# One modulation chunk of a two-block transformer kernel, loaded through the weight ring of a later mixer

## The chip, the cores and the metric

The kernel runs on one core of a Trainium2 chip. The metric is the device time of one execution in microseconds (us); of several runs the median is taken. The engines are named PE (TensorE; PEld is its weight load), DVE (VectorE), ACT (ScalarE), POOL (GpSimd) and SP (SyncE, which here only issues DMAs).

## What is computed

The input x has 256 rows of 1024 columns, all float32. Two blocks of two layers each run one after the other. A layer of the first block has a feed-forward, an attention mixer and a second feed-forward; a layer of the second block has a mixer of retention and pooling, and a feed-forward. Each of them is modulated by a conditioning vector c. Cut to what matters here, a layer of the second block is

```python
mod = silu(c) @ w_ada[l] + b_ada[l]
sh1, sc1, g1, sh2, sc2, g2 = split(mod, 6)
h = rmsnorm(x, norm1[l]) * (1 + sc1) + sh1
proj = h @ w_in[l]                      # 1024 x 5632: q, k, v, gate, pool input, two branch gates
...                                     # retention, pooling, merge
x = x + g1 * (merged @ w_out[l])
h2 = rmsnorm(x, norm2[l]) * (1 + sc2) + sh2
gate, up = split(h2 @ w_ffn_in[l], 2)
x = x + g2 * ((silu(gate) * up) @ w_ffn_out[l])
```

A layer of the first block has nine such modulation vectors. One vector of 1024 values is called a chunk; there are 2 x 9 + 2 x 6 = 30. A chunk is a product of one row with a 1024 x 1024 matrix: 4 MB of weights are read for one vector.

## The kernel before

**Phases.** The ten phases run one after another. In this text F0 to F5 are the six feed-forwards, M1a and M1b the attention mixers, M2a and M2b the mixers of the second block. The order is F0, M1a, F1, F2, M1b, F3, M2a, F4, M2b, F5. All weights are cut into units of 128 x 1024 floats (512 KB). A feed-forward has 66 units (11 steps of four gate/up units and two down units), M2a and M2b have 66 too: eleven strips of four units for the input projection (strips 0 to 10), then the output products.

**The ring.** SP loads units in pairs into six slots of `weights_raw` (`RING`), always in program order; a pair is issued once the two units that held its slots are used (`lo_done`). ACT rounds each unit to `weights_hi` (`hi_static`, line 693), DVE takes the rest into `weights_lo` (`lo_static`, line 1152, which counts `lo_done`), and PE makes three products for each block (lines 1826 to 1828, hi x hi, lo x hi, hi x lo). `weights_hi` and `weights_lo` have seven slots (`PARTS`): the hi part of unit n waits until PE has counted unit n - 7 as done (`mm_done`).

**The chunks.** The first two are made on PE before F0. The others are spread over the feed-forwards by `MOD_CHUNKS`: F0 makes six, F1, F2 and F3 five each, F4 six (23 to 28), F5 one (29). POOL issues their loads (line 432) into a ring of four slots in the arena. DVE adds each unit, times one value of silu(c), to `mod_acc` (`mod_unit`, line 1170 for the first of a chunk, line 1173 for the others). In a phase with six chunks the eighth unit of each chunk is left to PE (`on_pe`). When a chunk is complete, PE sums `mod_acc` over the partitions (`mod_sum`, line 1893) and DVE stores the vector (`mod_store`, lines 1184 to 1188). POOL also sends the gate of the phase to DRAM and back in between (`gate_bcast`, after the 22nd load).

**Mixer M2b.** DVE goes through the strips: it takes the four lo parts of strip s, then copies what it has to copy of strip s-1. Between strips 3 and 5 it copies transposed queries and keys (line 1745), and after strip 7's lo parts it makes the first retention scores (`probs`, lines 1723 and 1724), for which PE waits. PE's order is strips 0 to 3, two turns (line 2295), the first half of strip 4, two more turns, the rest of strips 4 and 5, three units of strip 6, two score products (line 2304), the fourth unit, the value products (line 2312) with the other scores, strips 7 to 9, transposes (line 1928), strip 10, more transposes.

Of the kernel before, what the change touches and what calls it, by code (L numbers as in the profile page):

```python
# [18 lines left out]
F32 = mybir.dt.float32  # L19
# [56 lines left out]
MOD_CHUNKS = [(2, 8), (8, 13), (13, 18), (18, 23), (23, 29), (29, 30)]  # L76
# [4 lines left out]

def on_pe(m):

    if m < MOD_FIRST_UNITS:
        return True
    c0, c1 = next(c for c in MOD_CHUNKS if 8 * c[0] <= m < 8 * c[1])
    return m % 8 == 7 and c1 - c0 > 5


def taken(m):  # L90

    return sum(not on_pe(i) for i in range(m))
# [141 lines left out]
def build(nc, A, out):  # L234
    with ExitStack() as ctx:
# [113 lines left out]

        n = RING  # L350
        phases = []
        for blk in range(2):
            for l in range(DEPTH):
# [8 lines left out]
                else:  # L362
                    phases.append(("mid2", n, dict(l=l, g=V_N1 + 8 * l, mod=m0)))
                    n += UNITS_MID2
# [24 lines left out]
        def sum_bank(chunk):  # L389
            return 2 + chunk if chunk < MOD_CHUNKS[0][0] else MB  # L390
# [28 lines left out]

        def mod_load(eng, m):  # L420

            name, layer, col = mod_source(m // 8)
            k, was = m % 8, m - MOD_RING
# [24 lines left out]
        def mod_wait(eng, m):  # L448

            same = [i for i in range(m + 1) if mod_sem(i) == mod_sem(m)]  # L450
# [6 lines left out]
        def _(sp):  # L457
# [39 lines left out]
            for kind, n0, a in phases:  # L497
# [47 lines left out]
                else:  # L545
                    l = a["l"]
                    for s in range(11):
                        strip_pairs(n0 + 4 * s, A["w_in_2"][l], KD, 512 * s, 512)
                    for k in range(0, KD, 2):
                        if k == 4:  # L550

                            nn = n0 + 48
# [5 lines left out]
                        nn = n0 + 44 + k + (2 if k >= 4 else 0)  # L558
                        rows_pair(nn, A["w_ret_o_2"][l], P * k)
                    for k in range(0, 4, 2):  # L560
                        nn = n0 + 54 + k
                        rows_pair(nn, A["w_pool_o_2"][l], P * k)
                    for k in range(0, KD, 2):
                        nn = n0 + 58 + k
# [114 lines left out]
        def _(act):  # L679
# [8 lines left out]
            def hi_static(n, width):  # L688
# [4 lines left out]
                nc.scalar.activation(whi[:, n % PARTS, 0:width], raw[:, slot, 0:width], ACT.Copy).then_inc(S("hi_done"), 1)  # L693
# [155 lines left out]
            for kind, n0, a in phases:  # L849
# [202 lines left out]
                else:  # L1052
                    m = mid2_n[0]
                    l = a["l"]
                    mid2_n[0] += 1

                    def strip(s):
                        act.wait_ge(S("mm_done"), n0 + 4 * s + 4)
# [15 lines left out]
                    def split_strip(s):  # L1074
                        for u in range(4):
                            hi_static(n0 + 4 * s + u, SLOT)
# [15 lines left out]
                    for u in range(32, 34):  # L1092
                        hi_static(n0 + u, SLOT)
# [7 lines left out]
                    for u in range(34, 36):  # L1101
                        hi_static(n0 + u, SLOT)
# [8 lines left out]
                    for g in range(2):  # L1111
                        act.wait_ge(S("pool_ready"), 2 * m + g + 1)
                        nc.scalar.activation(pool_parts(whi, n0 + 48, g), bank[6 + g][:, :], ACT.Copy)\
                            .then_inc(S("phi_done"), 1)
                    hi_static(n0 + 48, 256)
                    hi_static(n0 + 49, 256)
                    for u in range(50, 54):
                        hi_static(n0 + u, SLOT)
                    split_groups(4, vec[:, V_PS + 4 * l:V_PS + 4 * l + 4], products=n0 + 49)
                    for u in range(54, 62):  # L1120
                        hi_static(n0 + u, SLOT)
# [1367 lines left out]
```

## Time and profile before

| | |
|---|---|
| median of three runs | 1846.24 us (1843.24 to 1847.56) |
| profiled execution, its own time | 1844.28 us |
| its span, first to last instruction | 1842.5 us |
| mean granted TensorE clock, share of full speed | 0.995 |
| busy: PE, DVE, ACT, POOL | 97%, 73%, 50%, 9% of the span |
| HBM | 436.80 MB read, 238 GB/s over the span |

How to read it: PE's busy share says little, since matmuls are pipelined and overlap in the records. What a phase loses shows in the difference between two phases with the same products, and in what PE waits for there. In a wait, the first number is the sum in us, the second how often, the third the longest. In a row of the chain or of a timeline, the first number is the start in us from the span's beginning, the second the duration.

### The profile page before, as it was taken

To read this page: it belongs to the slowest core of one execution; us is meant where nothing else is said; L and a number is where in the kernel's file an instruction comes from. 1 tells how busy PE (TensorE), PEld (TensorE's weight loads), DVE (VectorE), ACT (ScalarE), POOL (GpSimd) and SP (SyncE) were. 2 spreads that over 40 slices of the span, in tenths; PEclk is the share of its full clock that TensorE was granted. 3 is DMA by queue.
4 is the path that set the end of the run, shared out by engine and by line. 5 is a ranking of instruction groups with operands and counts; after the bars stand their busy time and mean duration, and the time that the engine had idled before them with its cause. 6 is when DMAs were issued, how large, how long until landed. Compare 5 with 4: busy or idle time off the path is not lost.

```text
span 1842.5 us, 24266 instructions
## 1 busy us (share of the span) xinstructions
PE 1789.8 (97%) x9140; PEld 1456.1 (79%) x9140; DVE 1341.6 (73%) x1825; ACT 919.6 (50%) x1504; POOL 174.4 (9%) x359
## 2 busy tenths in 40 slices
PE   6999999999999999999999999999999999999998
PEld 3877779788877887887888788877778788878886
DVE  6887777787878778777788866477777766577455
ACT  4343467743455434777344644446343644454344
POOL 3011110111101110111111000001111000000000
PEclk8999999999999999999999999999999999999999
DMA  8989842498969796425899555457898554557652
GB/s 324 325 289 352 296 153 102 160 322 297 330 205 328 281 360 232 150 93 183 320 328 322 189 206 181 170 178 264 314 332 320 203 189 139 187 179 243 217 189 85
DMA packets 241444, 439.49 MB, mean 239 GB/s; under 512 B 15200, under 2 KB 157360, under 8 KB 241200
## 3 DMA queue, kind: packets, MB, share of 16 engines
q1 hardware_dynamic: 206608, 311.78, 50.0%
q0 software_dynamic: 34016, 122.74, 17.4%
q10 hardware_dynamic: 704, 3.42, 0.5%
q8 instruction: 72, 1.18, 0.3%
q14 instruction: 44, 0.36, 0.1%
HBM read 436.80 MB, written 1.09 MB: 238 GB/s over the span
## 4 chain that ended last, share of the span: by engine, by line
PE 76%; DVE 10%; DMA 8%; ACT 3%; issue 2%; SPq 0%; POOL 0%; DVEq 0%; ACTq 0%
PE bank L1826 23%; PE bank L1828 22%; PE bank L1827 22%; DVE weights_lo L1152 5%; DMA arena<-in_w_mod 2%; DMA weights_raw<-in_w_ffn_in 2%; DMA arena<-in_w_ada 1%; PE bank L2017 1%; DVE mod_acc L1173 1%; DMA weights_raw<-in_w_mod 1%; ACT weights_hi L693 1%; DVE x L1305 1%; DVE arena L1299 1%; ACT arena L734 1%; PE bank L2211 1%
## 5 line engine op out<-in xcount | busy, mean ns | idle before, releaser
L1152 DVE TENSOR_TENSOR weights_lo<-weights_raw,weights_hi 128x1024 fp32r<-128x1024 f32 (+2 forms) x584 | 671.6, 1200 | 127.5 <-ACT weights_hi L693 126.3
L1826 PE MATMUL bank<-weights_hi,hT_hi 128*128 128x512 f32 (+2 forms) x1696 | 670.0, 395 | 10.7 <-DVE hT_lo L1269 8.8
L1828 PE MATMUL bank<-weights_hi,hT_lo 128*128 128x512 f32 (+2 forms) x1696 | 658.3, 388 | 0.0
L1827 PE MATMUL bank<-weights_lo,hT_hi 128*128 128x512 f32 (+2 forms) x1696 | 657.1, 387 | 0.0
L693 ACT ACTIVATE weights_hi<-weights_raw 128x1024 fp32r<-128x1024 f32 (+2 forms) x584 | 567.7, 1038 | 83.0 <-PE bank L1828 27.8
L1826 PEld LDWEIGHTS bank<-weights_hi,hT_hi 128*128 128x128 f32 x1696 | 318.5, 188 | 78.0 <-issue 7.4
L1828 PEld LDWEIGHTS bank<-weights_hi,hT_lo 128*128 128x128 f32 x1696 | 318.3, 188 | 65.3
L1827 PEld LDWEIGHTS bank<-weights_lo,hT_hi 128*128 128x128 f32 x1696 | 318.9, 188 | 59.6
L869 ACT ACTIVATE actT_hi<-bank 128x512 fp32r<-128x512 f32 x66 | 39.5, 599 | 483.9 <-PE bank L2017 483.9
L1173 DVE SCALAR_TENSOR_TENSOR mod_acc<-arena,silu_cond,mod_acc 128x1024 f32<-128x1024 f32 x184 | 236.2, 1284 | 47.1 <-DMA arena<-in_w_ada 17.0
L1826 PE MATMUL bank<-weights_hi,actT_hi 128*128 128x512 f32 (+1 forms) x616 | 243.7, 396 | 2.8 <-DVE weights_lo L1152 2.7
L1827 PE MATMUL bank<-weights_lo,actT_hi 128*128 128x512 f32 (+1 forms) x616 | 238.8, 388 | 0.0
L1828 PE MATMUL bank<-weights_hi,actT_lo 128*128 128x512 f32 (+1 forms) x616 | 238.7, 388 | 0.0
L1826 PEld LDWEIGHTS bank<-weights_hi,actT_hi 128*128 128x128 f32 x616 | 116.0, 188 | 39.2 <-issue 14.4
L1828 PEld LDWEIGHTS bank<-weights_hi,actT_lo 128*128 128x128 f32 x616 | 116.1, 188 | 23.9
L1827 PEld LDWEIGHTS bank<-weights_lo,actT_hi 128*128 128x128 f32 x616 | 116.0, 188 | 21.6
L1445 DVE TENSOR_TENSOR actT_lo<-bank,actT_hi 128x512 fp32r<-128x512 f32 x66 | 45.5, 689 | 116.5 <-ACT actT_hi L869 116.5
L432 POOL DMA_DIRECT2D arena<-in_w_mod x128 | 67.8, 531 | 420.4 <-DVE mod_acc L1173 202.4
L432 POOL DMA_DIRECT2D arena<-in_w_ada x96 | 50.7, 530 | 292.1 <-DVE mod_acc L1173 155.3
L675 POOL TENSOR_TENSOR x<-x,arena 128x512 f32<-128x512 f32 x10 | 12.8, 1280 | 683.1 <-DVE arena L1299 683.1
L864 ACT ACTIVATE arena<-bank 128x256 f32<-128x256 f32 x132 | 43.4, 381 | 66.6 <-PE bank L1828 66.6
L1440 DVE TENSOR_TENSOR arena<-arena,bank 128x256 f32<-128x256 f32 x132 | 49.1, 412 | 8.4 <-ACT arena L864 8.4
(279 smaller groups left out, 1219.3 us busy)
## 6 DMA issues: line engine op xcount, KB each, us to landing
weights_raw<-in_w_ffn_gu SPq DMA_DIRECT2D x176, 512.0 KB, 5.7
arena<-in_w_mod POOLq DMA_DIRECT2D x128, 512.0 KB, 6.7
weights_raw<-in_w_in SPq DMA_DIRECT2D x104, 512.0 KB, 4.8
arena<-in_w_ada POOLq DMA_DIRECT2D x96, 512.0 KB, 6.6
weights_raw<-in_w_ffn_down SPq DMA_DIRECT2D x88, 512.0 KB, 5.0
weights_raw<-in_w_ffn_in SPq DMA_DIRECT2D x88, 512.0 KB, 5.9
weights_raw<-in_w_ffn_out SPq DMA_DIRECT2D x44, 512.0 KB, 4.8
weights_raw<-in_w_out SPq DMA_DIRECT2D x32, 512.0 KB, 4.4
```

What stands on the lines that cost most here:

```text
L432: eng.dma_start(mod_tile(m), A[name][layer][k * P:(k + 1) * P, col:col + D]).then_inc(S(mod_sem(m)), 16)
L693: nc.scalar.activation(whi[:, n % PARTS, 0:width], raw[:, slot, 0:width], ACT.Copy).then_inc(S("hi_done"), 1)
L734: ins = nc.scalar.activation(to, src, ACT.Identity, scale=sclA[:, c:c + 1], bias=modc[:, 8 * a["mod"] + c:8 * a["mod"] + c + 1])
L864: nc.scalar.activation(sg_t[:, t, :], bank[gu_banks(j)[t]][:, 0:256], ACT.Silu).then_inc(S("silu_done"), 1)
L869: nc.scalar.activation(ahi[:, j % 2].rearrange("p k n -> p (k n)"), bank[ATB][:, :], ACT.Copy)\
L1152: V.tensor_tensor(wlo[:, n % PARTS, 0:width], raw[:, n % RING, 0:width], whi[:, n % PARTS, 0:width].bitcast(F32), ALU.subtract).then_inc(S ...
L1173: V.scalar_tensor_tensor(acc, w, sc, acc, ALU.mult, ALU.add).then_inc(S("mod_used"), 1)
L1440: ins = V.tensor_tensor(act_t[:, t, :], sg_t[:, t, :], bank[gu_banks(j)[t]][:, 256:512], ALU.mult)
L1445: V.tensor_tensor(alo[:, j % 2].rearrange("p k n -> p (k n)"), bank[ATB][:, :], ahi[:, j % 2].rearrange("p k n -> p (k n)").bitcast(F32), ...
L1826: T.matmul(o, sh, wh, start=start, stop=False)
L1827: T.matmul(o, sh, wl, start=False, stop=False)
L1828: return T.matmul(o, sl, wh, start=False, stop=stop)
```

## The change

Chunk 28 (the scale vector of the last feed-forward) leaves F4. F4 keeps five chunks, 23 to 27, and since five chunks leave no unit to PE, DVE there has 40 units of chunk work in place of 42, PE none in place of six. The eight units of chunk 28 are loaded in M2b by SP, through the ring of raw weights, two ahead of each of strips 4 to 7; DVE takes them straight out of their ring slots ahead of that strip's lo parts. The unit numbers of M2b behind strip 3 are shifted by the function `at`, and `credit` lets the last unit ahead of a pair count for three in `hi_done` and `mm_done`, since nobody rounds or multiplies the pair. PE sums chunk 28 in the middle of strip 10 into bank 5, and waits for it to be stored before it transposes into that bank.

```diff
-MOD_CHUNKS = [(2, 8), (8, 13), (13, 18), (18, 23), (23, 29), (29, 30)]
+MOD_CHUNKS = [(2, 8), (8, 13), (13, 18), (18, 23), (23, 28), (29, 30)]
+RAW_CHUNK = 28
+RAW_STRIP = 4
...
+            return lambda i: n0 + i + (2 * min(max(i // 4 - RAW_STRIP + 1, 0), 4) if l == 1 else 0)
...
+            return raw_at(4 * (RAW_STRIP + k // 2)) - 2 + k % 2
...
+            return 3 if n in ahead_of_raw else 1
...
                     for s in range(11):
-                        strip_pairs(n0 + 4 * s, A["w_in_2"][l], KD, 512 * s, 512)
+                        if l == 1 and RAW_STRIP <= s < RAW_STRIP + 4:
+                            name, layer, col = mod_source(RAW_CHUNK)
+                            nn = raw_unit(2 * (s - RAW_STRIP))
+                            sp.wait_ge(S("lo_done"), nn - RING + 2)
+                            for u in range(2):
+                                k = 2 * (s - RAW_STRIP) + u
+                                sp.dma_start(raw[:, nn % RING + u, :], A[name][layer][k * P:(k + 1) * P, col:col + D])\
+                                    .then_inc(S(f"w_loaded{nn % RING // 2}"), 16)
+                        strip_pairs(at(4 * s), A["w_in_2"][l], KD, 512 * s, 512)
...
+            def raw_mod_unit(k):
...
+                    V.tensor_scalar(acc, w, sc, None, ALU.mult).then_inc(S("lo_done"), 1)
+                else:
+                    dve.wait_ge(S("lo_done"), n)
+                    V.scalar_tensor_tensor(acc, w, sc, acc, ALU.mult, ALU.add).then_inc(S("lo_done"), 1)
...
                     def split_strip(s):
+                        if l == 1 and RAW_STRIP <= s < RAW_STRIP + 4:
+                            raw_mod_unit(2 * (s - RAW_STRIP))
+                            raw_mod_unit(2 * (s - RAW_STRIP) + 1)
                         for u in range(4):
-                            lo_static(n0 + 4 * s + u, SLOT)
+                            lo_static(at(4 * s + u), SLOT)
...
                         split_strip(s)
+                    if l == 1:
+                        mod_store(RAW_CHUNK)
...
-                    strip(10)
+                    strip(10, 0, 2)
+                    if a["l"] == 1:
+                        mod_sum(RAW_CHUNK)
+                    strip(10, 2, 4)
+                    if a["l"] == 1:
+                        pe.wait_ge(S("mod_stored"), RAW_CHUNK + 1)
                     transposes(ret, KD, first=4)
```

The two intermediate steps of `mod_store` wait on a common DVE counter now, not on two semaphores of their own; their instructions are the same.

Three places show how the instructions stand. The first is DVE in M2b, from the lo parts of strip 3 to the first scores. Before (lines of the kernel before; 1152 the lo parts, 1714 and 1745 copies, 1723 the scores):

```order
L1152 TENSOR_TENSOR weights_lo<-weights_raw,weights_hi 128x1024 [waits hi_done] x4
L1714 COPY arena<-bank 128x512 [waits mm_done]
L1152 TENSOR_TENSOR weights_lo<-weights_raw,weights_hi 128x1024 [waits hi_done] x4
L1714 COPY arena<-bank 128x512 [waits mm_done]
L1745 COPY arena<-bank 128x512 [waits qkT2_ready] x2
L1152 TENSOR_TENSOR weights_lo<-weights_raw,weights_hi 128x1024 [waits hi_done] x12
L1723 TENSOR_TENSOR arena<-bank,arena 128x256 [waits ret_scores]
```

The same stretch in the changed kernel, from strip 4 on (1186 is the old 1152, 1761 the old 1714, 1792 the old 1745, 1770 the old 1723):

```order
L1216 TENSOR_SCALAR mod_acc<-weights_raw,silu_cond 128x1024 [waits mod_summed,w_loaded0]
L1219 SCALAR_TENSOR_TENSOR mod_acc<-weights_raw,silu_cond,mod_acc 128x1024 [waits lo_done,w_loaded0]
L1186 TENSOR_TENSOR weights_lo<-weights_raw,weights_hi 128x1024 [waits hi_done] x4
L1761 COPY arena<-bank 128x512 [waits mm_done]
L1792 COPY arena<-bank 128x512 [waits qkT2_ready] x2
L1219 SCALAR_TENSOR_TENSOR mod_acc<-weights_raw,silu_cond,mod_acc 128x1024 [waits lo_done,w_loaded0] x2
L1186 TENSOR_TENSOR weights_lo<-weights_raw,weights_hi 128x1024 [waits hi_done] x4
L1219 SCALAR_TENSOR_TENSOR mod_acc<-weights_raw,silu_cond,mod_acc 128x1024 [waits lo_done,w_loaded0] x2
L1186 TENSOR_TENSOR weights_lo<-weights_raw,weights_hi 128x1024 [waits hi_done] x4
L1219 SCALAR_TENSOR_TENSOR mod_acc<-weights_raw,silu_cond,mod_acc 128x1024 [waits lo_done,w_loaded0] x2
L1186 TENSOR_TENSOR weights_lo<-weights_raw,weights_hi 128x1024 [waits hi_done] x4
L1770 TENSOR_TENSOR arena<-bank,arena 128x256 [waits ret_scores]
```

Two chunk instructions stand ahead of each strip's four lo parts, and the second, third and fourth pair stand behind nothing but lo parts and copies.

The second place is PE in F4, the last of its chunk sums but one of the products around it. Before:

```order
L1828 MATMUL bank<-weights_hi,hT_lo 128x512
L1893 MATMUL bank<-mod_acc,con 32x256 [waits mod_stored,mod_loaded3,mod_used,gate_copied]
L1893 MATMUL bank<-mod_acc,con 32x256 x3
L1893 MATMUL bank<-arena,silu_cond 32x256 x4
L1826 MATMUL bank<-weights_hi,actT_hi 128x512 [waits lo_done,alo_done]
```

And in the changed kernel:

```order
L1877 MATMUL bank<-weights_hi,hT_lo 128x512
L1945 MATMUL bank<-mod_acc,con 32x256 [waits mod_stored,mod_used,gate_copied]
L1945 MATMUL bank<-mod_acc,con 32x256 x3
L1875 MATMUL bank<-weights_hi,actT_hi 128x512 [waits lo_done,alo_done]
L1876 MATMUL bank<-weights_lo,actT_hi 128x512
```

The four products with the chunk's eighth unit and the wait for its load (`mod_loaded3`) are gone from each sum; F4 had six such sums and has five.

The third place is PE at the end of strip 10 of M2b. Before:

```order
L1827 MATMUL bank<-weights_lo,hT_hi 128x512
L1828 MATMUL bank<-weights_hi,hT_lo 128x512
L1928 MATMUL bank<-con,arena 128x128 x8
L2358 MATMUL bank<-arena 128x128 [waits hlo_done]
L2359 MATMUL bank<-arena 128x128
```

And in the changed kernel:

```order
L1876 MATMUL bank<-weights_lo,hT_hi 128x512
L1877 MATMUL bank<-weights_hi,hT_lo 128x512
L1980 MATMUL bank<-con,arena 128x128 [waits mod_stored]
L1980 MATMUL bank<-con,arena 128x128 x7
L2415 MATMUL bank<-arena 128x128 [waits hlo_done]
```

The transposes now wait for the stored chunk. The sum itself (four products of line 1945) stands 24 products earlier.

## Rows read from the trace of the kernel before

**Rows 1.** The page: part 4, the chain's shares; part 5, one group (| busy, mean ns).

```profile
PE 76%; DVE 10%; DMA 8%; ACT 3%; issue 2%; SPq 0%; POOL 0%; DVEq 0%; ACTq 0%
...
L693 ACT ACTIVATE weights_hi<-weights_raw 128x1024 fp32r<-128x1024 f32 (+2 forms) x584 | 567.7, 1038 | 83.0 <-PE bank L1828 27.8
```

**Rows 2.** Busy by stretch: F3, F4, M2b (stretch, length, busy PE..POOL, clock, DMA share, GB/s).

```profile
852.88:1046.28 193.40, 192.38 (x898) 154.83 (x897) 154.94 (x183) 91.52 (x135) 23.51 (x43) 1.00 0.83 291
...
1245.32:1447.52 202.20, 196.06 (x954) 156.56 (x953) 156.64 (x188) 91.99 (x135) 27.63 (x51) 1.00 0.84 299
1447.52:1646.25 198.73, 196.83 (x954) 163.29 (x953) 126.24 (x163) 99.98 (x142) 2.37 (x3) 1.00 0.51 174
```

**Rows 3.** Waits of PE in F4.

```profile
PE bank L2017 <- DVE arena L1440: 2.2, 1, 2.2
PE bank L1826 <- DVE weights_lo L1152: 1.9, 2, 1.3
PE bank L1893 <- DMA arena<-in_w_ada: 1.3, 1, 1.3
```

**Rows 4.** Waits of DVE for chunk loads; the first row in F3, the other in F4.

```profile
DVE mod_acc L1173 <- DMA arena<-in_w_ada: 1.5, 2, 0.8
...
DVE mod_acc L1173 <- DMA arena<-in_w_ada: 15.5, 6, 4.6
```

**Rows 5.** The chain that ended last, in F4 (start, duration, what).

```profile
1352.14 12.15 DMA weights_raw<-in_w_ffn_in
```

**Rows 6.** Timeline of PE around a chunk sum, in F3 and then in F4.

```profile
894.12 0.39 PE L1828 MATMUL bank<-weights_hi,hT_lo 128*128 128x512 f32 x1
...
895.00 0.50 PE L1826 MATMUL bank<-weights_hi,actT_hi 128*128 128x512 f32 x1
...
1286.56 0.39 PE L1828 MATMUL bank<-weights_hi,hT_lo 128*128 128x512 f32 x1
...
1287.88 0.50 PE L1826 MATMUL bank<-weights_hi,actT_hi 128*128 128x512 f32 x1
```

**Rows 7.** Timeline of DVE in M2b (in brackets: idle before, and what ended it).

```profile
1500.63 0.69 DVE L1745 COPY arena<-bank 128x512 f32<-128x512 f32 x1 [5.50 <-PE bank L2295]
1502.64 4.63 DVE L1152 TENSOR_TENSOR weights_lo<-weights_raw,weights_hi 128x1024 fp32r<-128x1024 f32 x4 [1.32 <-ACT weights_hi L693]
...
1519.48 4.63 DVE L1152 TENSOR_TENSOR weights_lo<-weights_raw,weights_hi 128x1024 fp32r<-128x1024 f32 x4 [5.90 <-ACT weights_hi L693]
1526.42 0.42 DVE L1723 TENSOR_TENSOR arena<-bank,arena 128x256 f32<-128x256 f32 x1 [2.31 <-PE bank L2305]
...
1584.38 1.29 DVE L1283 TENSOR_TENSOR hT_lo<-bank,hT_hi 128x512 fp32r<-128x512 f32 x2 [5.72 <-ACT hT_hi L794]
```

**Rows 8.** Instructions on the chunk sums in F4: min, median and max in ns.

```profile
L1173 DVE SCALAR_TENSOR_TENSOR mod_acc<-arena,silu_cond,mod_acc x36: 1273/1284/1287, 1263.6 to 1427.7; 128x1024 f32<-128x1024 f32 x36
```

**Rows 9.** Weight loads: landing in M2b to 1530, at F4's end; M2b's fullest stretch.

```profile
DMA to landing us min/median/max: 3.7/4.8/6.9
...
weights_raw<-in_w_in SPq DMA_DIRECT2D x2, 512.0 KB, 10.0
...
1506.30:1517.20 10.90, 10.90 (x49) 9.01 (x48) 5.70 (x5) 5.45 (x7) 0.00 (x0) 1.00 0.98 342
```

**Rows 10.** Timeline of PE in M2b.

```profile
1500.78 0.48 PE L1826 MATMUL bank<-weights_hi,hT_hi 128*128 128x512 f32 x1
1501.10 0.39 PE L1827 MATMUL bank<-weights_lo,hT_hi 128*128 128x512 f32 x1
1501.33 0.40 PE L1828 MATMUL bank<-weights_hi,hT_lo 128*128 128x512 f32 x1
...
1525.47 0.71 PE L2304 MATMUL bank<-arena 64*128 64x256 f32 x4
...
1529.21 0.38 PE L2312 MATMUL bank<-arena 128*128 128x128 f32 x2
```

**Rows 11.** Timeline of DVE in F5: the first instruction of storing a chunk.

```profile
1689.21 0.41 DVE L1184 TENSOR_TENSOR arena<-bank,con 128x256 f32<-128x256 f32 x1
```

More of the change, by code:

```diff
@@ L79, with in_raw @@
 GATE_LOAD = 22
+def in_raw(m):
+    return m // 8 == RAW_CHUNK
 def on_pe(m):
+    if in_raw(m):
+        return False
     if m < MOD_FIRST_UNITS:
@@ L90, in taken @@
 def taken(m):
-    return sum(not on_pe(i) for i in range(m))
+    return sum(not on_pe(i) and not in_raw(i) for i in range(m))
 def mod_slot(f, b):
@@ L389, in sum_bank @@
         def sum_bank(chunk):
-            return 2 + chunk if chunk < MOD_CHUNKS[0][0] else MB
+            return 2 + chunk if chunk < MOD_CHUNKS[0][0] else 5 if chunk == RAW_CHUNK else MB
         def x_group(g, i):
@@ L417, in latent, with raw_unit, credit @@
             return (src, ahi[:, 0, c, :], alo[:, 0, c, :]) if c < 2 else (src, kvhi[:, 0, :], kvlo[:, 0, :])
+        raw_at = phases[-2][2]["at"]
+        ahead_of_raw = [raw_at(4 * s) - 3 for s in range(RAW_STRIP, RAW_STRIP + 4)]
+        def raw_unit(k):
+            return raw_at(4 * (RAW_STRIP + k // 2)) - 2 + k % 2
+        def credit(n):
+            return 3 if n in ahead_of_raw else 1
         def mod_load(eng, m):
             name, layer, col = mod_source(m // 8)
-            k, was = m % 8, m - MOD_RING
+            k = m % 8
+            was = max(i for i in range(-MOD_RING, m) if (m - i) % MOD_RING == 0 and not in_raw(i))
             if m < MOD_FIRST_UNITS:
@@ L448, in mod_wait @@
         def mod_wait(eng, m):
-            same = [i for i in range(m + 1) if mod_sem(i) == mod_sem(m)]
+            same = [i for i in range(m + 1) if mod_sem(i) == mod_sem(m) and not in_raw(i)]
             eng.wait_ge(S(mod_sem(m)), 16 * len(same))
@@ L692, in hi_static @@
                 need(act, S("mm_done"), n - PARTS + 1)
-                nc.scalar.activation(whi[:, n % PARTS, 0:width], raw[:, slot, 0:width], ACT.Copy).then_inc(S("hi_done"), 1)
+                nc.scalar.activation(whi[:, n % PARTS, 0:width], raw[:, slot, 0:width], ACT.Copy).then_inc(S("hi_done"), credit(n))
             act.dma_start(con[:, 0:C_FIRST], A["con"][:, 0:C_FIRST]).then_inc(S("const_loaded"), 16)
@@ L1882, in mod_sum @@
                 m = 8 * chunk + 7
-                pe.wait_ge(S("mod_used"), taken(m + 1))
+                if chunk == RAW_CHUNK:
+                    pe.wait_ge(S("lo_done"), raw_unit(7) + 1)
+                else:
+                    pe.wait_ge(S("mod_used"), taken(m + 1))
                 pe.wait_ge(S("mod_stored"), chunk)
@@ L2424, in _ @@
                     pe.wait_ge(S("hlo_done"), split + 2)
-                    last_three(n0 + 63, [(c, hhi, hlo) for c in range(5, 8)], ("hlo_done", split + 3))
+                    last_three(at(63), [(c, hhi, hlo) for c in range(5, 8)], ("hlo_done", split + 3))
 INPUTS = ["x", "c", "positions", "rel_bias", "norm_g", "w_mod", "b_mod", "w_ffn1_gu", "w_ffn1_down", "w_in", "q_a_norm",
```

107 lines of the change are left out of this document (56 added, 51 removed).

## The prediction

> **What bounds the kernel.** I began with the chain that ended last on the page [rows 1]. PE holds 76% of it, DVE, DMAs and ACT 21%. So a saving off PE counts only in a stretch where the chain has left PE. I then put the phases side by side [rows 2]. F3 and F4 have the same 66 units of products; F3 makes five chunks in 193.40 us, F4 six in 202.20 us. PE's busy time differs by 3.68 us (192.38 to 196.06) and its idle time by 5.1 us (1.02 to 6.14). The waits of PE in F4 add up to 5.4 us, for lo parts, for the activation that hangs on them, and for a chunk load [rows 3]. The waits of DVE say what is late there: it stands 15.5 us for chunk loads in F4, 1.5 us in F3 [rows 4]. The chain in F4 accordingly runs through DMAs, one of them a weight load of 12.15 us [rows 5]. F4 is thus the one feed-forward behind the start in which the sixth chunk is more than loads and DVE can hide. M2b is another picture: PE is busy 196.83 of 198.73 us, DVE only 126.24, and the DMA engines 51% [rows 2].
>
> **F4, step by step.** With six chunks PE adds a second set of four products to every sum. A sum costs the gap between the products around it, less one product's pitch of 0.23 us (1501.10 to 1501.33) [rows 10]: in F4 1287.88 - 1286.56 - 0.23 = 1.09 us, in F3 895.00 - 894.12 - 0.23 = 0.65 us [rows 6]. Six of the one and five of the other are 6.54 and 3.25 us, so 3.29 us leave PE. DVE loses two chunk instructions of 1.284 us [rows 8], POOL's queue eight of 48 loads with their waits, and the DMA engines 4.2 MB. That leaves F4 with what F3 has on every engine: 40 chunk instructions, four in each step, five short sums, the same units. I take F3's time for it: 193.40 - 202.20 = **-8.80 us**. The two parts agree: 3.29 us of sums and 5.4 us of waits make 8.7. A bound from below is the sums alone, -3.3 us; no more than -8.8 is to be had, since F3 is PE's own pace but for 1.02 us of idle time.
>
> **M2b, what comes onto PE.** One short sum in strip 10, with products before and behind it: **+0.65 us**. Behind strip 10 PE now waits for the stored chunk. The sum ends half a strip (5.5 us, 24 products of 0.23) ahead of that wait, and DVE stores it behind strip 11's lo parts, in three short instructions, the first of them 0.41 us [rows 11], so about 1.2 us. DVE stands idle 5.72 us at this very place before [rows 7], so I cost the wait at nothing. If that cover were gone, the transposes behind it would be late by up to 1.2 us.
>
> **M2b, what comes onto DVE, ACT and SP.** Eight chunk instructions, at most 8 x 1.284 = 10.3 us [rows 8], a pair ahead of each strip's lo parts. Strips 4 and 6 have the most room, strips 5 and 7 the least.
> - Strip 5: DVE is free at 1500.63 + 0.69 = 1501.3 and waited 1.32 us for ACT before [rows 7]. Two chunk instructions end at 1503.9; the first lo part (4.63 / 4 = 1.16 us) at 1505.1. PE gets to strip 5 after 24 products from 1500.78, the first 0.32 and the others 0.23 us: 1506.4 [rows 10]. 1.3 us are left.
> - Strip 7: the numbering skips two places in the seven hi slots, so ACT can't round the fourth unit before PE is through the third unit of strip 6. That is at 1525.47, where PE turns to the scores [rows 10]. One hi part of 1.04 us [rows 1] and a lo part of 1.16 us end at 1527.9 with their handovers, and DVE begins the scores there in place of 1526.42 [rows 7]. Two instructions of at most 0.42 us end at 1528.7; PE comes for them at 1529.21 [rows 10]. 0.5 us are left.
> - The loads: six units in a strip of 10.9 us are 3.15 MB, 289 GB/s; the same queue moved 342 GB/s in a strip-long stretch [rows 9]. A load lands 4.8 us after issue in the median, 6.9 at worst [rows 9]. At the worst, with strip 5 used up at 1503.9 + 4.6 = 1508.5, strip 6's second pair lands at 1515.4 and is used up at 1517.6; strip 7's second pair is issued then and lands at 1524.5, still ahead of 1525.47. SP waits in order, and its queue holds nothing but this ring.
>
> So DVE's 10.3 us are hidden, by 1.3 and 0.5 us at the tightest. The bounds of M2b's cost are +0.65 us (nothing is removed there, so no gain is possible) and 0.65 + 10.3 = +11 us, all of DVE's work on the path. I take +0.65 us, since each place can be followed.
>
> **Sum.** -8.80 + 0.65 = -8.15 us. The profiled execution took 1844.28 us, so 1836.1 us; the median of the runs lies 1.96 us above it, and my number is **1838.1 us**, against that median of 1846.24 us.
>
> **Rivals.**
> - *The shared queue* (slightly less gain). Before, chunk loads stood in POOL's queue and weights in SP's; now a chunk pair stands ahead of weights in one queue. If a weight pair had to let the chunk pair through first, it would land 1.05 MB / 342 GB/s = 3.1 us later than at the worst above: strip 7's second pair at 1527.6, its last lo part at 1529.8, the first scores at 1530.6, 1.4 us after PE wants them. 1838.1 + 1.4 = 1839.5 us. For it speaks the stretch of 342 GB/s at a DMA share of 0.98, against it that a pair is issued only when one is used, three in a strip of 10.9 us, so some 3.6 us apart. The Trainium skill speaks for this rival (DMA: Bandwidth & Descriptors, section on queues, rings and completion order): a DMA engine takes turns between the queues that have work, while within one queue it takes descriptors in their order. By that rule the time would be the 1839.5 us, by the rows alone 1838.1; of landings in a mixed queue no row here shows anything.
> - *The ring becomes the bound* (slower). In four strips two of six slots carry no strip weights. If load, hi part, two lo parts and two chunk instructions of a pair followed one another without overlap, a turn of the ring would be landing + 1.04 + 2.32 + 2.57 us against the strip's 10.9 us. It decides from a landing of 7.0 us on: then a turn is 12.9 us, and four strips lose the 8.15 us again. With the 10.0 us that the same weights took at F4's end beside chunk loads [rows 9] it is 15.9 us, 4 x 5.0 = +20 us, 1858 us. Against it: landings of at most 6.9 us in M2b, and chunk and weight pairs that lie in different slots and do overlap.
> - *It doesn't do what it says* (no change to speak of). F4's waits could come from its own weights and not from the sixth chunk. Then only the sums go, -3.29 + 0.65, 1843.6 us. Against it: the long waits are for chunk loads by name [rows 4].
>
> **How the numbers follow.** A measurement of this kernel can tell some 0.2%, 3.7 us, from no change. Forecast 0.76, shared queue 0.13, ring 0.05, no effect 0.04, the rest 0.02 to either side. The first two are faster by more than 3.7 us: 0.90; no effect and part of the rest are within: 0.05; the ring is slower: 0.05. The range runs from the fastest run shown less 8.8 us, 1834.4, to the slowest less 8.15 us plus twice the queue's price, 1847.56 - 8.15 + 2.8 = 1842.2 us.
>
> **What would show it.** F4 should be 193.4 us from first tile to first tile with no wait of PE over 0.5 us; its five sums should cost 0.65 us each; M2b should be 199.4 us, with no new wait of PE for lo parts in strips 5 to 8, and DVE's first scores about 1.5 us later against PE's than before. PE's wait for the stored chunk should be no row at all. The prediction is wrong if F4 keeps waits for lo parts, if M2b grows by more than 2 us, or if F5 or M2a change by more than a few tenths.

## The result, and the profile after

The kernel before took 1843.81 us (median of five runs, 1843.24 to 1847.56: the three already shown and two more), the changed kernel **1833.94 us** (five runs, 1832.75 to 1836.74). The ratio is 0.9941, 95% interval 0.9927 to 0.9954: faster by 0.59%. Predicted were 1838.1 us and a range of 1834.4 to 1842.2 us. The direction and the place were right, and the number lies 0.5 us outside the range. The profiled execution took 1833.31 us, 10.97 us less than that of before, where the prediction expected 8.15 us less.

Busy time by stretch in the changed kernel; F0, M2a, F4 and M2b, columns as in [rows 2]:

```profile
36.30:242.20 205.90, 197.31 (x1075) 157.03 (x1074) 165.34 (x194) 90.23 (x131) 28.36 (x54) 1.00 0.86 307
1044.08:1242.80 198.72, 196.73 (x954) 163.31 (x953) 126.25 (x162) 99.99 (x142) 2.38 (x3) 1.00 0.53 183
1242.80:1436.21 193.41, 192.38 (x898) 154.87 (x897) 155.01 (x182) 91.63 (x135) 23.45 (x43) 1.00 0.82 291
1436.21:1635.25 199.04, 197.56 (x962) 163.39 (x961) 136.71 (x173) 100.56 (x142) 2.38 (x3) 1.00 0.56 194
```

F4 is F3 now, to 0.01 us: 8.79 us less than in [rows 2]. M2b took 199.04 us, 0.31 us more, with PE 0.73 us busier. But F0, which the change does not touch, took 205.90 us, and in the kernel before:

```profile
36.30:244.40 208.10, 198.51 (x1074) 158.02 (x1074) 165.34 (x195) 90.36 (x131) 28.35 (x54) 0.99 0.85 303
```

So 2.2 us of the 10.97 stand in F0: 1.20 us of PE's busy time (198.51 to 197.31) and 1.0 us of its idle time. A part is PE's clock. The same four microseconds near F0's end, before and then after:

```profile
234.00:238.00 4.00, 4.00 (x12) 3.05 (x11) 2.11 (x4) 3.42 (x5) 0.00 (x0) 0.57 0.87 333
```

```profile
234.00:238.00 4.00, 4.00 (x18) 3.29 (x19) 3.53 (x6) 3.33 (x7) 0.00 (x0) 1.00 0.65 247
```

PE is busy throughout in both, but at a granted clock of 0.57 (most of the stretch at half speed, 1.2 GHz) it gets 12 products done, at full speed 18.

The waits in F4 of the changed kernel, PE's (all there are) and DVE's for chunk loads:

```profile
PE bank L1875 <- DVE hT_lo L1313: 0.7, 2, 0.5
PE bank L2069 <- DVE arena L1484: 0.2, 1, 0.2
```

```profile
DVE mod_acc L1207 <- DMA arena<-in_w_ada: 1.0, 2, 0.6
```

The waits of [rows 3] are gone, DVE's 15.5 us of [rows 4] are 1.0. Those 15.5 us were not all: a chunk's first unit has a line of its own (1170), and it waited too in F4 of the kernel before,

```profile
DVE mod_acc L1170 <- DMA arena<-in_w_ada: 7.5, 2, 4.8
```

so DVE stood 23.0 us for chunk loads there, in eight waits; in the changed kernel that line has no wait. A sum in F4, and the one sum in M2b, on PE's timeline:

```profile
1284.05 0.39 PE L1877 MATMUL bank<-weights_hi,hT_lo 128*128 128x512 f32 x1
1284.37 0.64 PE L1945 MATMUL bank<-mod_acc,con 128*32 128x256 f32 x8
1284.93 0.50 PE L1875 MATMUL bank<-weights_hi,actT_hi 128*128 128x512 f32 x1
...
1565.55 0.39 PE L1877 MATMUL bank<-weights_hi,hT_lo 128*128 128x512 f32 x1
1565.87 0.64 PE L1945 MATMUL bank<-mod_acc,con 128*32 128x256 f32 x8
1566.44 0.50 PE L1875 MATMUL bank<-weights_hi,hT_hi 128*128 128x512 f32 x1
```

They cost 1284.93 - 1284.05 - 0.23 = 0.65 us and 0.66 us, as [rows 6] gave for a short sum. In M2b, DVE's pairs ahead of strips 5 to 7, the first scores on DVE with PE's score and value products around them, and the store of the chunk:

```profile
1489.91 2.66 DVE L1219 SCALAR_TENSOR_TENSOR mod_acc<-weights_raw,silu_cond,mod_acc 128x1024 f32<-128x1024 f32 x2
...
1497.49 2.67 DVE L1219 SCALAR_TENSOR_TENSOR mod_acc<-weights_raw,silu_cond,mod_acc 128x1024 f32<-128x1024 f32 x2 [0.38 <-DMA weights_raw<-in_w_ada]
...
1507.27 2.67 DVE L1219 SCALAR_TENSOR_TENSOR mod_acc<-weights_raw,silu_cond,mod_acc 128x1024 f32<-128x1024 f32 x2 [0.15 <-DMA weights_raw<-in_w_ada]
...
1514.14 0.71 PE L2356 MATMUL bank<-arena 64*128 64x256 f32 x4
...
1516.54 0.42 DVE L1770 TENSOR_TENSOR arena<-bank,arena 128x256 f32<-128x256 f32 x1
1516.87 0.28 DVE L1771 TENSOR_TENSOR arena<-bank,arena 128x128 f32<-128x128 f32 x1
...
1517.88 0.38 PE L2364 MATMUL bank<-arena 128*128 128x128 f32 x2
...
1567.22 0.41 DVE L1230 TENSOR_TENSOR arena<-bank,con 128x256 f32<-128x256 f32 x1
...
1573.83 1.29 DVE L1327 TENSOR_TENSOR hT_lo<-bank,hT_hi 128x512 fp32r<-128x512 f32 x2 [5.53 <-ACT hT_hi L828]
```

DVE waits 0.4 us at most for a pair's load. The first scores begin 1516.54 - 1514.14 = 2.40 us behind PE's score products; before it was 1526.42 - 1525.47 = 0.95 us [rows 7, 10], so they are 1.45 us later. The two instructions that PE needs end at 1516.87 + 0.28 = 1517.15, and PE comes for them at 1517.88. After the store DVE is idle 5.53 us still. PE's waits in M2b, all there are, and how long the loads of weights and of the chunk took from issue to landing in M2b up to 1519:

```profile
PE bank L1875 <- DVE hT_lo L1313: 0.7, 2, 0.5
PE bank L2009 <- ACT arena L759: 0.7, 1, 0.7
```

```profile
DMA to landing us min/median/max: 3.6/4.9/6.7
```

PE waits there for no lo part, no score and no stored chunk.

### The profile page after: what moved, and what is told of

Its sections match the earlier page's. It is cut to its first block, busy times and chain, and to the rows that moved or that the text cites. A ratio compares the mean times of both kernels' runs of the same rounds, so it can differ in the third digit from the quotient of the medians.

```text
span 1831.5 us, 24177 instructions
## 1 busy us (share of the span) xinstructions
PE 1785.2 (97%) x9092; PEld 1453.6 (79%) x9092; DVE 1350.4 (74%) x1831; ACT 919.8 (50%) x1504; POOL 170.0 (9%) x351
## 4 chain that ended last, share of the span: by engine, by line
PE 82%; DVE 8%; DMA 4%; ACT 3%; issue 2%; SPq 0%; DVEq 0%; ACTq 0%
PE bank L1875 25%; PE bank L1877 24%; PE bank L1876 24%; DVE weights_lo L1186 4%; DMA arena<-in_w_mod 2%; PE bank L2069 2%; DMA weights_raw<-in_w_mod 1%; DVE mod_acc L1207 1%; ACT weights_hi L727 1%; PE bank L1945 1%; ACT arena L768 1%; DVE arena L1343 1%; DVE x L1349 1%; DMA weights_raw<-in_w_ffn_in 1%; PE bank L2263 1%
## 5 line engine op out<-in xcount | busy, mean ns | idle before, releaser
L1875 PE MATMUL bank<-weights_hi,hT_hi 128*128 128x512 f32 (+2 forms) x1696 | 670.0, 395 | 10.7 <-DVE hT_lo L1313 8.8
L457 POOL DMA_DIRECT2D arena<-in_w_mod x128 | 67.9, 531 | 420.9 <-DVE mod_acc L1207 204.1
L457 POOL DMA_DIRECT2D arena<-in_w_ada x88 | 46.5, 530 | 274.0 <-DVE mod_acc L1207 133.6
```

Of the source, the lines that this page charges most:

```text
L457: eng.dma_start(mod_tile(m), A[name][layer][k * P:(k + 1) * P, col:col + D]).then_inc(S(mod_sem(m)), 16)
L1875: T.matmul(o, sh, wh, start=start, stop=False)
```

## The experiments

What was open is whether the F0 difference belongs to the change (theory A: no, F0 varies by itself; rival B: yes), what in F4 really kept PE waiting (loads, work, or the ring between them), and how much room M2b has. The lengths of phases are from first hT_lo tile to first hT_lo tile, as in [rows 2]. Ratios are to the kernel before, measured beside each run, with a 95% interval in brackets. Of the phases not listed F1 to F3 and F5 repeat within 0.1 us in all profiles, M2a within 0.8.

**The kernel before again** (no edit), measured beside the next two runs and beside the chunk left out.

> The kernel before, unchanged, against itself. Theory A (the first feed-forward F0, which the edit does not touch, varies from execution to execution; its half-speed stretch of PE at 234 to 237.5 us in the first profile is one such case): ratio 1.000, times between 1843 and 1848 us, and F0 in this profile anywhere between 205.9 and 208.1 us, while F1 to F5 repeat within 0.3 us. Theory B (the edit itself shortened F0): ratio 1.000 as well, but F0 is 208.1 us again within 0.3 us, with the half-speed stretch at its end.

1845.50 us against 1844.91 us, ratio 1.000 (0.9991 to 1.0009). F0 was 211.15 us, above what either theory had given it, and F4 **203.61 us**, where 202.20 within 0.3 us had been expected; M2b 198.24. F4's stretch, and PE behind the wait at its end:

```profile
1248.13:1451.74 203.61, 197.44 (x954) 157.75 (x953) 156.67 (x187) 91.94 (x135) 27.75 (x51) 0.99 0.83 297
```

```profile
1440.08 0.66 PE L2017 MATMUL bank<-con,arena 128*128 128x128 f32 x4 [2.33 <-DVE arena L1440]
...
1441.80 0.63 PE L1826 MATMUL bank<-weights_hi,actT_hi 128*128 128x512 f32 x1
1442.23 0.63 PE L1827 MATMUL bank<-weights_lo,actT_hi 128*128 128x512 f32 x1
...
1445.39 0.40 PE L1828 MATMUL bank<-weights_hi,actT_lo 128*128 128x512 f32 x1
1445.62 0.39 PE L1826 MATMUL bank<-weights_hi,actT_hi 128*128 128x512 f32 x1
```

The same 954 products took 1.38 us more busy time than in [rows 2]: behind the wait they follow each other at 0.43 us, half speed, for some 3.4 us, then at 0.23 again. In the first profile, after a wait of 2.18 us at the same place, they went on at 0.23. The granted clock behind the wait (the last number but two), here and then in the first profile:

```profile
1440.80:1444.00 3.20, 3.20 (x9) 2.42 (x9) 2.18 (x5) 3.18 (x4) 0.00 (x0) 0.50 1.02 349
```

```profile
1437.30:1440.50 3.20, 3.18 (x16) 2.35 (x16) 2.29 (x5) 2.56 (x3) 0.00 (x0) 1.00 0.99 329
```

So F4 of the kernel before is not one number.

**The changed kernel again** (no edit).

> The changed kernel, unchanged, once more. Theory A: 8.5 us below the kernel before in the mean of several runs (F4 -8.8, M2b +0.3), ratio 0.9954, and the 10.97 us between the two profiled executions do not repeat as such: F0 lies between 205.9 and 208.1 us, the other phases as in the first profile within 0.3 us. Theory B: 10 to 11 us below, ratio 0.9943, F0 205.9 us again.

1836.09 us, ratio 0.9946 (0.9932 to 0.9960). F0 209.34 us, F4 193.42, M2b 199.21: the short F0 did not repeat, and it came out above the 208.1 us that theory A had given it at most.

**The new store alone**, in the kernel before (the first of its two steps is shown, shortened):

```diff
-V.tensor_tensor(modm[:, :, :], ...).then_inc(S("mod_masked"), 1)
-dve.wait_ge(S("mod_masked"), chunk + 1)
+then(V.tensor_tensor(modm[:, :, :], ...))
```

> The kernel before with one part of the change alone: the two waits inside the store of a chunk's sums go over DVE's own step counter and not over two semaphores of their own. It is the only instruction of the change that F0 executes. Theory A: nothing, ratio 1.000 within 0.1%, F0 between 205.9 and 208.1 us. Theory B: the part of the gain that F0 showed, -2.2 us, ratio 0.9988, F0 205.9 us, all other phases as before.

Ratio 0.9996 (0.9987 to 1.0005), F0 208.60 us, F4 **204.12 us** with half-speed products behind a wait of 2.9 us. The one part of the change that F0 executes shows no effect there.

**The changed kernel a third time**, run later, beside the uneven pace and F0's earlier chunk work below.

> The changed kernel a third time, beside the two others on the same chip. Theory A: every phase but F0 within 0.5 us of its other profiles (F4 193.4, M2b 199.0 to 199.5), F0 anywhere between 205.9 and 209.5 us, median between 1833 and 1837 us.

1836.22 us against 1843.95 us, ratio 0.9953 (0.9938 to 0.9967); F4 193.40, M2b 199.38, and F0 210.76, above what theory A had given it. Side by side (us):

| profile | F0 | F4 | M2b |
|---|---|---|---|
| before: first, again, with the new store | 208.10, 211.15, 208.60 | 202.20, 203.61, 204.12 | 198.73, 198.24, 198.33 |
| changed: first, second, third | 205.88, 209.34, 210.76 | 193.41, 193.42, 193.40 | 199.04, 199.21, 199.38 |

F0 overlaps between the kernels. In the six profiles of the kernel before and its variants it took 207.41 to 211.15 us (mean 209.0), in the eight of the changed kernel and of variants that leave F0 alone 205.88 to 210.76 us (mean 208.4), so no part of it is shown to belong to the change. F4's mean falls from 203.31 to 193.41, **-9.9 us**; M2b's rises from 198.43 to 199.21, **+0.8 us**; together -9.1 us. All runs of the kernel before in the study, 103, have a median of 1844.59 us (1840.33 to 1848.66), the 16 of the changed kernel 1835.78 us (1832.41 to 1839.62): -8.8 us. The three profiled executions of the kernel before (1844.28, 1848.04, 1846.37 us) lie 1.6 us above that median in the mean, so F4's -9.9 us may be somewhat too much.

**The chunk left out**: no loads, work, sum or store of chunk 28 anywhere (two of the edits).

```diff
-                        if l == 1 and RAW_STRIP <= s < RAW_STRIP + 4:
+                        if False:
...
-                    if a["l"] == 1:
-                        mod_sum(RAW_CHUNK)
```

> The changed kernel with chunk 28 left out of the computation altogether: no loads, no chunk instructions, no sum and no store of it; its part of the modulation stays at the bias. So F4 makes five chunks and M2b none. Against the changed kernel this gives the whole price of the chunk in M2b. By the prediction M2b takes 198.73 us, as before, and the changed kernel pays 0.65 us for the chunk; by its first profile (M2b 199.04) it pays 0.3 us. The rival that the ring costs more, hidden in the measured gain, expects this kernel 2 us or more faster than the changed one. F4 is 193.4 us by both.

1835.54 us (changed kernel beside it: 1836.09); M2b 198.84. Against this one profile the chunk costs M2b 0.2 to 0.5 us, while PE is busy 196.76 us in place of 197.57, 0.8 us less. The difference of the two is PE's wait for the activation at M2b's boundary, 1.3 us here, 0.7 to 1.0 us in the changed kernel's three profiles. There is no hidden price of 2 us.

**Loads alone, in F4** of the changed kernel (the line that issues them; it stands twice).

```diff
+                        if f == 4 and (m - units[0]) % 5 == 4:
+                            unused_load((m - units[0]) // 5)
```

> The changed kernel, and in F4 POOL's queue loads the eight units of chunk 28 besides, one after every five of the others, into a place that nobody reads. So F4 moves the bytes of six chunks and DVE and PE work for five; the chunk itself is still made in M2b. Theory A (F4's waits came from the loads): the waits of PE at F4's end come back without the sums, F4 at 193.4 + 5 = 198 us or more. Theory B (they came from DVE, which has to wait in order for late chunk loads ahead of the lo parts): nobody waits for these loads, F4 stays within 1 us of 193.4 us.

F4 193.38 us at 313 GB/s, more bytes per us than the kernel before moved there, and PE's waits are as in the changed kernel. Ratio 0.9952 (0.9939 to 0.9966). So the bytes alone cost nothing, and theory A fell. Theory B is what this run leaves; it does not show it yet.

**Work alone**, in the kernel before (parts of the edit):

```diff
+            if no_load(m):
+                return
...
-                w, acc = modw[:, m % MOD_RING, :], modacc[:, chunk % 2, :]
+                w, acc = modw[:, k % 3 if no_load(m) else m % MOD_RING, :], modacc[:, chunk % 2, :]
```

> The kernel before, without the loads of chunk 28 in F4: DVE's seven instructions and PE's longer sums for six chunks are as before, but chunk 28's read tiles that hold chunk 27 still, so this chunk's numbers are another's. F4 moves the bytes of five chunks and does the work of six. If the waits of PE came from the bytes or from waiting for them, only the sums are left, 193.4 + 3.3 = 196.7 us, and no PE wait over 0.7 us at F4's end. If they came from DVE's work, F4 keeps 202 us and more.

1840.12 us, ratio 0.9979 (0.9970 to 0.9988); F4 199.86 us, between the two: the wait ahead of the last turn is gone, but PE still waits 2.0 us for lo parts and 1.3 us for a chunk load, and DVE 16.2 us for chunk loads of the other five chunks. Neither side had this right; the next run says what remained.

**The eighth unit on DVE**, six chunks in F4, in the kernel before:

```diff
-    return m % 8 == 7 and c1 - c0 > 5
+    return m % 8 == 7 and c1 - c0 > 5 and c0 != 23
```

> The kernel before, with six chunks in F4, but the eighth unit of each chunk is a DVE instruction like the other seven and not a second set of products in PE's sum: DVE has 48 chunk instructions, 7.7 us more, and the sums on PE are short, 0.65 us each. Theory (an eighth unit held one of the four tiles of chunk weights until PE's sum, and POOL's queue behind it stood: DVE's waits of 15 to 23 us for chunk loads come from there): DVE's waits for chunk loads fall under 5 us and F4 takes 193.4 + 0.65 = 194 to 195 us, for six chunks. Rival (six chunks are too much for DVE, with its lo parts in the same order): F4 at 202 us or more, with PE waiting for lo parts.

F4 202.38 us, ratio 0.9994 (0.9985 to 1.0003): the theory of the held tile fell. DVE's waits point to something else. There are eight, three of them shown:

```profile
1282.66 0.76 DVE L1170 TENSOR_SCALAR mod_acc<-arena,silu_cond 128x1024 f32<-128x1024 f32 x1 [3.17 <-DMA arena<-in_w_ada]
1299.68 1.28 DVE L1173 SCALAR_TENSOR_TENSOR mod_acc<-arena,silu_cond,mod_acc 128x1024 f32<-128x1024 f32 x1 [1.85 <-DMA arena<-in_w_ada]
...
1425.12 1.28 DVE L1173 SCALAR_TENSOR_TENSOR mod_acc<-arena,silu_cond,mod_acc 128x1024 f32<-128x1024 f32 x1 [3.71 <-DMA arena<-in_w_ada]
```

`mod_slot` spreads 48 units over ten strips (a strip is here one of F4's steps): two strips get four, eight get five. There are eight such strips and eight waits, each at the strip's last unit. The ring has four tiles, so a fifth unit's load can start only once the first unit of the same strip is used.

The kernel before has the same pattern. With the eighth units that are left to PE counted in, its 48 units fall on the strips as 4, 5, 4, 5, 6, 4, 5, 4, 5, 6. DVE's waits of over 1 us stand at the end of strips 2, 4, 5, 7, 9 and 10, and in no strip with four units. Those of strips 4 and 5:

```profile
1321.08 1.28 DVE L1173 SCALAR_TENSOR_TENSOR mod_acc<-arena,silu_cond,mod_acc 128x1024 f32<-128x1024 f32 x1 [3.64 <-DMA arena<-in_w_ada]
...
1341.07 1.28 DVE L1173 SCALAR_TENSOR_TENSOR mod_acc<-arena,silu_cond,mod_acc 128x1024 f32<-128x1024 f32 x1 [4.28 <-DMA arena<-in_w_ada]
```

PE's waits follow three of the six: 1.31 us at 1324.25, 1.32 and 0.56 us at 1342.61 and 1344.23, and 2.18 us at 1437.16, behind strip 10. This also answers the run with the work alone: without chunk 28's loads strips 9 and 10 are down to three units and none, and just their waits, and PE's behind strip 10, are gone; strips 2, 4, 5 and 7 still wait.

**Five chunks at an uneven pace**, in the changed kernel, to test the fifth unit in a strip:

```diff
+    if f == 4:
+        to = [min(len(units), 4 * e + e % 2) for e in (b - 1, b)]
```

> The changed kernel, with F4's 40 chunk instructions at a pace of five, three, five, three in a strip and not four in each: the same loads, the same work, the same sums in the same strips. Theory A (the ring has four tiles; a fifth unit in a strip needs a tile that is loaded only when the strip's first unit has been used, and DVE, which works in order, stands 3 to 5 us for it with the lo parts behind): DVE waits 3 to 5 us for a chunk load in each of the five strips with five units, 15 to 25 us in all in place of 1.0, as in the kernel before, and PE waits for lo parts or for the activation in some of them, F4 at 194 to 200 us. Theory B (it is the amount of work and bytes that counts): F4 stays at 193.4 us, DVE's waits for chunk loads under 5 us.

Five strips with five units, five waits of 2.3 to 3.6 us, two of them shown, and behind one of them PE stands 3.36 us for lo parts:

```profile
1269.97 1.29 DVE L1209 SCALAR_TENSOR_TENSOR mod_acc<-arena,silu_cond,mod_acc 128x1024 f32<-128x1024 f32 x1 [2.67 <-DMA arena<-in_w_ada]
1304.94 1.29 DVE L1209 SCALAR_TENSOR_TENSOR mod_acc<-arena,silu_cond,mod_acc 128x1024 f32<-128x1024 f32 x1 [3.59 <-DMA arena<-in_w_ada]
```

```profile
1273.13 0.47 PE L1877 MATMUL bank<-weights_hi,actT_hi 128*128 128x512 f32 x1 [3.36 <-DVE weights_lo L1188]
1273.44 0.48 PE L1878 MATMUL bank<-weights_lo,actT_hi 128*128 128x512 f32 x1
1273.72 0.63 PE L1879 MATMUL bank<-weights_hi,actT_lo 128*128 128x512 f32 x1
```

```profile
1244.93:1443.59 198.66, 194.28 (x898) 155.97 (x897) 154.27 (x182) 91.50 (x135) 23.43 (x43) 0.99 0.82 283
```

The same loads, work and sums as in the changed kernel: F4 198.66 us, +5.25; 3.4 of them the wait, 1.9 more busy time of the same 898 products, which go at half speed from 1273.7 on. Ratio 0.9973 (0.9963 to 0.9983). The median of its ten runs, 1839.58 us, lies 3.4 us above the changed kernel beside it (1836.22); the profiled execution, 1841.31 us, was one of the slower ones. So four units in a strip fit the ring, and with a fifth DVE waits for a load; only one of the five waits reached PE. A fifth instruction is also 1.29 us more work in its strip: without DVE's wait of 2.67 us some 0.7 of PE's 3.36 us would be left (an estimate from these rows). A ring of five tiles was not tried.

**The chunk work doubled in M2b.**

```diff
+                then(V.scalar_tensor_tensor(spare, w, sc, w, ALU.mult, ALU.add))
```

> The changed kernel with a second DVE instruction of the same size (1.28 us) beside each of the eight chunk instructions in M2b, into an accumulator that is free there: DVE has 20.5 us of chunk work in M2b in place of 10.3. By the prediction's slacks, 1.3 us in strip 5 and 0.5 us at the scores, 2.6 us more in a strip are 1.3 and 2.1 us too late, so M2b takes 199.1 + 3.4 = 202.5 us; with a slack that the prediction counted too small it is nearer to 199.1 us; if DVE's chunk work were on the path already, 199.1 + 10.3 = 209.4 us.

M2b 203.55 us, ratio 0.9976 (0.9964 to 0.9988). Two new waits of PE, at the two places that the prediction named:

```profile
PE bank L2368 <- DVE arena L1775: 2.6, 1, 2.6
PE bank L1879 <- DVE weights_lo L1186: 1.1, 1, 1.1
```

The first is for the scores (2.1 us expected), the second for lo parts, at 1499.07, strip 5 (1.3 expected). M2b is 4.3 us longer than the mean of the changed kernel's three profiles: 3.7 us are these waits, 0.5 us more busy time of PE.

**Strips 2 to 5 in place of 4 to 7.**

```diff
-RAW_STRIP = 4
+RAW_STRIP = 2
```

> The changed kernel with its four chunk pairs ahead of strips 2 to 5 in place of 4 to 7 of M2b. By the prediction (all of DVE's work in M2b is hidden, the tightest place being strip 7 and the scores behind it) M2b is the same within 0.3 us, 198.9 to 199.5 us, and so is the kernel. If the scores behind strip 7 were late on the path, M2b would be shorter by up to 0.5 us; if strips 2 and 3, whose results DVE copies, have no room, longer.

A miss: M2b 201.21 us, 2.0 us longer than the changed kernel's mean. The kernel as a whole, 1836.81 us, ratio 0.9960 (0.9947 to 0.9972), is not clear of the changed kernel's spread. DVE and PE at strip 3, which starts late:

```profile
1469.88 0.68 DVE L1272 TENSOR_TENSOR arena<-arena 128x512 f32<-128x512 f32 x1
1470.48 2.67 DVE L1219 SCALAR_TENSOR_TENSOR mod_acc<-weights_raw,silu_cond,mod_acc 128x1024 f32<-128x1024 f32 x2
1473.07 4.62 DVE L1186 TENSOR_TENSOR weights_lo<-weights_raw,weights_hi 128x1024 fp32r<-128x1024 f32 x4
```

```profile
1474.43 0.47 PE L1875 MATMUL bank<-weights_hi,hT_hi 128*128 128x512 f32 x1 [1.51 <-DVE weights_lo L1186]
```

Between the lo parts of strips 2 and 3 DVE turns queries and keys, twelve instructions of 0.69 us (the last one is shown), and the pair stands behind them with no idle time to use. "Hidden in M2b" is a property of the strips chosen, not of the mixer.

**Products of zeros in a wait.** In the changed kernel twelve ahead of F0's last turn, in the kernel before eight ahead of F4's:

```diff
+                    if f == 0:
+                        for _ in range(12):
+                            T.matmul(bank[ATB][:, 0:256], zero_hi[:, 0:P], zero_hi[:, :], start=True, stop=True)
```

> The changed kernel with twelve products of zeros on PE, 256 columns each, ahead of the last turn of F0, where PE stood idle 2.6 to 3.3 us in the profiles, some 2.3 us of work. Theory A (PE's idle time at F0's end is what the granted clock's fall to half follows on, and the fall costs about 1.6 us where it comes): no fall at F0's end in this profile, F0 at 205.9 to 207.5 us, and the median 1 to 2 us below the changed kernel's, at 1834 us. Rival: the clock falls whatever PE does in that gap, F0 is 208 to 211 us as in three of the four profiles with a fall, and the median stays at 1835 to 1836 us, or rises if the products delay the turn.

> The kernel before with eight products of zeros on PE ahead of the last turn of F4, where PE stood idle 2.2 to 2.9 us. Theory A (the 1.4 to 1.9 us by which F4 was longer in two of three profiles of the kernel before are PE's clock, which falls to half behind this idle time in some executions): no fall at F4's end here, F4 at 202 us or a little less, the mean about 1 us below the kernel before. Rival (the idle time itself varies, the clock has nothing to do with it): F4 between 202.2 and 204.1 us as before, no change of the median.

Neither moved the time beyond the uncertainty: 1835.19 us, ratio 0.9948 (0.9936 to 0.9961), and 1844.83 us, ratio 1.0003 (0.9994 to 1.0012). In both profiles no half-speed stretch came at the filled place (F0 207.06, F4 202.08 us), but in the first one they came in M1a and M1b, which were 0.8 and 1.0 us longer than in any other profile. The one in M1a, behind a wait of 0.78 us:

```profile
326.05:329.46 3.41, 3.41 (x20) 3.41 (x18) 1.15 (x5) 1.51 (x5) 0.00 (x0) 0.50 0.65 222
```

The changed kernel's first profile has no half-speed stretch at F0's end without any filling, so one profile each can't show that filling keeps the clock up.

**F0 by the same lights**: its eighth units on DVE, and its chunk work a strip earlier.

```diff
-    return m % 8 == 7 and c1 - c0 > 5
+    return False
```

```diff
-    late = 1 if f == 0 else 0
+    late = 0
```

> The changed kernel with the same edit in F0, the one feed-forward that still makes six chunks: all 48 units on DVE, short sums on PE. By the theory of the tiles held for PE, F0's sums are 6 x 0.44 = 2.6 us shorter, its DVE waits for chunk loads of 24 us get smaller, the idle time of PE at its end goes and the clock's fall with it: F0 below 204 us and the median at 1832 us or lower, less than both kernels. By the rival (DVE's work in F0 is the bound, with the window bias besides), F0 is 209 us or more and the kernel slower than the changed one.

> The changed kernel, with F0's chunk work spread over ten strips and not nine (it begins a strip earlier): 42 DVE instructions at four in a strip and five in two of them, where now six strips have five. If F0's waits are of F4's kind, DVE waits less for chunk loads than the 24 us of now and F0 is 2 to 4 us shorter, 203 to 206 us, and the kernel faster than the changed one by as much, 1832 us. If the start of F0 has no room for it (its weights, the window bias and the chunk tiles come through the same DMA engines), F0 is as long or longer, 208 us and more.

Neither gained, and in both the theory that had expected a gain fell. The first is slower than the changed kernel: 1842.51 us, 0.9991 (0.9982 to 1.0000), with F0 212.57. The second has 1838.15 us, 0.9964 (0.9950 to 0.9977), 1.9 us above the changed kernel beside it, with intervals that overlap; its F0, 209.80, lies among the changed kernel's. DVE still waits 25 us for chunk loads in both: 48 units in nine or ten strips are more than four a strip, wherever they are put. No version tried is faster than the changed kernel by more than the noise; the lowest, with zeros in F0, has 1835.19 us against 1835.78 us.

## Why the prediction was right in its place and wrong in its number

- **F4, -8.80.** Against the execution from which it was worked out it is -8.79, by the steps given: five sums of 0.65 us, no wait of PE above 0.5 us. Taking F3's time for F4's new time was right. Taking one profile's 202.20 us for its old time was not.
- **"No more than -8.8 is to be had": this is the step that failed.** It took [rows 2] for the F4 of the kernel before, and the low end of the range, 1843.24 - 8.8 = 1834.4 us, stands on it. That profile was the shortest of three; the others were 1.4 and 1.9 us longer, because behind the last wait of F4 PE went at half speed for some 3 us, which the sum put at nothing, and in one of them the wait itself was 0.7 us longer. What the change takes away is the waits and, in some executions, the slow stretch behind them: -8.8, -10.2 and -10.7 us in the three profiles, -9.9 us in the mean.
- **Why F4 waited.** "More than loads and DVE can hide" was too loose. Loads alone cost nothing. DVE's waits are those of a fifth unit in a strip against a ring of four tiles: those of over 1 us stand in every strip with more than four units and in no other, and they come back when the same 40 units are paced five and three (198.66 us against 193.41 with the same work). The prediction had the fact at hand, "four in each step", and did not use it. It also read 15.5 us of DVE's waits off [rows 4], where there were 23.0.
- **M2b, +0.65.** The sum costs 0.66 us; M2b grew by 0.31 us in the first pair of profiles and by 0.8 us in the means, since PE's wait at its boundary varies by 0.6 us. The slacks of 1.3 and 0.5 us in strips 5 and 7 are about right: with 2.6 us more PE waited 1.1 us in strip 5, which leaves 1.5 us, and at the scores the changed kernel's rows have 1517.88 - 1517.15 = 0.7 us. The first scores came 1.45 us later, as said, and the stored chunk makes no wait.
- **The sum, -8.15.** It is -9.1 us by the mean phases and -8.8 us by the medians of all runs, 0.7 to 1 us more than forecast. F4's term is the one that the profiles show too small. How much too small is not settled: the three comparisons of the two kernels gave -9.9, -8.8 and -7.7 us.
- **The number 1838.1 failed by its base more than by its sum.** The step was "against that median of 1846.24 us", of three runs; 103 runs have 1844.59 us. From there the same -8.15 us gives 1836.4 us, and all runs of the changed kernel have 1835.78 us. The range's low end was three runs' fastest less 8.8 us; those three span 4.3 us, the 103 span 8.3 us. That the result fell below the range is in part chance: the five runs first measured lie 1.8 us below the changed kernel's median of all, which is inside the range.
- **"F5 or M2a change by more than a few tenths"** would have been wrong signs; M2a changed by 0.3, F5 not at all. F0 stood in no step, and its difference of 2.2 us, which did not repeat, is a fifth of what the two profiles differ by.
- **The rivals.** The shared queue did not show: DVE's longest wait for a pair is 0.38 us, PE waits for no lo part in M2b, and loads in the mixed queue landed after 3.6 to 6.7 us, median 4.9, where the weights alone had taken 3.7 to 6.9, median 4.8 [rows 9]. The rule of the Trainium skill (DMA: Bandwidth & Descriptors, section on queues, rings and completion order), that one queue takes its descriptors in order, is neither borne out nor refuted by these landings. The ring as bound and the change without effect are excluded by M2b's 199 us and F4's 193.4 us.

## What to carry to other kernels

A stretch in which PE hardly waits repeats to some hundredths of a microsecond (F4 after: 193.38 to 193.43 in ten profiles); one with waits is a draw (before: 202.2 to 204.1), so its worth is read from several executions, and the base of an absolute forecast from many runs. Work that is fed through a ring should use no more tiles in a step than the ring has: in F4 a fifth made DVE wait 1.3 to 4.8 us in every such step, and a part of these waits reached PE. What hides in one step of a phase need not in the next: here two strips earlier cost M2b 2 us.

## What was not expected of the hardware

After a wait of 2.1 to 3.4 us PE's granted clock is at half (1.2 of 2.4 GHz) for some 3 us, in the F0 of two profiles for 5.5 to 6, in some executions and not in others, at the same place and after nearly the same wait (F4 of the kernel before: 2.18 us without, 2.33 us with; the products then 0.43 us apart and not 0.23). In F4 it cost 1.1 to 1.9 us of busy time. In the changed kernel's F4, where no wait is longer than 0.5 us, none of ten profiles has it. But a long wait ahead of it is no condition: in one profile it came in M1a behind a wait of 0.78 us. What decides in the single case stays open; the two fillings did not settle it.
